# Moving the transposes of the prefix's modulation rows from one slot to three slots behind the group's last product

### Which function is being tuned?

```python
mod = jax.nn.silu(c) @ w_ada + b_ada
sh1, sc1, g1, sh2, sc2, g2 = jnp.split(mod[:, None, :], 6, axis=-1)
hn = rmsnorm(x, ln1_g) * (1.0 + sc1) + sh1
z = hn @ w_in
...                                   # four head groups A, B, C, D on z
mix = jnp.concatenate([o_a, o_b, o_c, o_d], axis=-1) @ w_out
x = x + g1 * mix
h2 = rmsnorm(x, ln2_g) * (1.0 + sc2) + sh2
x = x + g2 * (jnp.square(jax.nn.relu(h2 @ mlp_w1)) @ mlp_w2)
```

### Which lines change?

The step `modt` of the four prefix vectors, with the `modfin` steps that go with two of them, is put into the slot three behind the last product instead of one behind: slots 37, 49, 61 and 73 instead of 35, 47, 59 and 71. The copy `modrow` and all products keep their slots. The first product of the next vector stands two slots behind the last one, so it now comes ahead of the transposes.

```diff
         if n % MOD_UNITS == MOD_UNITS - 1:
             m = n // MOD_UNITS
             at(slot, ("modrow", m))
-            at(slot + 1, ("modt", m), *{4: [("modfin", 1)], 5: [("modfin", 2)]}.get(m, []))
+            at(slot + 3, ("modt", m), *{4: [("modfin", 1)], 5: [("modfin", 2)]}.get(m, []))
```

### What does the profiler show before the change?

One profiled execution on the slowest core, in us unless ns is written; L12 is line 12 of the kernel. 1 busy time (PEld: TensorE's weight loads), 2 busy tenths in 40 slices (PEclk: granted clock), 3 DMA queues, 4 the chain that ended last, 5 costly groups with the idle time before them and its releaser, 6 DMA issues.

```text
span 763.4 us, 12554 instructions; the slowest of 8 cores (750.3 to 763.4 us)
## 1 busy us (share of the span) xinstructions
PE 682.3 (89%) x4872; PEld 619.6 (81%) x4872; DVE 454.2 (60%) x917; ACT 379.9 (50%) x687; POOL 45.3 (6%) x45
## 2 busy tenths in 40 slices
PE   2559999999999999999899989568899999999995
PEld 0039888987888889889788988457789999999995
DVE  0065436847385695867759586765676666554552
ACT  0237634335544555555465554855565555544441
POOL 0300020001020201102011000000000000000001
PEclk9998999999999999999999998857888888899998
DMA  8875623272412213131131300111685555565551
GB/s 248 260 221 174 195 73 100 83 115 80 138 56 95 73 57 139 56 123 52 49 137 57 113 1 0 32 52 42 133 131 180 164 158 160 161 185 178 184 167 57
DMA packets 32166, 89.28 MB, mean 117 GB/s; under 512 B 4235, under 2 KB 12140, under 8 KB 31852
## 3 DMA queue, kind: packets, MB, share of 16 engines
q1 hardware_dynamic: 32108, 88.48, 39.6%
HBM read 86.46 MB, written 2.01 MB: 116 GB/s over the span
## 4 chain that ended last, share of the span: by engine, by line
PE 80%; ACT 5%; DMA 5%; DVE 5%; issue 4%; DVEq 0%; SPq 0%; ACTq 0%
PE bank L1417 21%; PE bank L1418 20%; PE bank L1419 20%; DMA raw<-w_ada_in 5%; PE bank L1602 4%; PE bank L1560 3%; PE mod_bank L1433 3%; PE bank L1547 2%; PE bank L1587 2%; PE bank L1529 1%; PE sum_bank L1451 1%; DVE left L1275 1%; PE bank L1504 1%; DMA raw<-w_strips_in 1%; DVE xcv L1045 1%
## 5 line engine op out<-in xcount | busy, mean ns | idle before, releaser
L1087 DVE TENSOR_TENSOR wring_l<-raw,wring_h 128x1024 fp32r<-128x1024 f32 x85 | 104.0, 1224 | 91.2 <-ACT wring_h L766 90.1
L766 ACT ACTIVATE wring_h<-raw 128x1024 fp32r<-128x1024 f32 x85 | 89.8, 1059 | 100.4 <-PE bank L1419 97.3
L1417 PE MATMUL bank<-h_h,wring_h 128*128 128x264 f32 (+1 forms) x424 | 130.8, 308 | 4.8 <-DVE h_l L1045 4.0
L1418 PE MATMUL bank<-h_h,wring_l 128*128 128x264 f32 (+1 forms) x424 | 128.7, 303 | 0.0
L1419 PE MATMUL bank<-h_l,wring_h 128*128 128x264 f32 (+1 forms) x424 | 128.5, 303 | 0.0
L1417 PE MATMUL bank<-wres_h,wring_h 128*128 128x264 f32 (+2 forms) x352 | 104.3, 296 | 0.0
L1418 PE MATMUL bank<-wres_h,wring_l 128*128 128x264 f32 (+2 forms) x352 | 102.9, 292 | 0.0
L1419 PE MATMUL bank<-wres_l,wring_h 128*128 128x264 f32 (+2 forms) x352 | 102.9, 292 | 0.0
L1417 PEld LDWEIGHTS bank<-h_h,wring_h 128*128 128x128 f32 x424 | 90.5, 213 | 7.0 <-issue 3.7
L1418 PEld LDWEIGHTS bank<-h_h,wring_l 128*128 128x128 f32 x424 | 90.5, 213 | 0.1
L1419 PEld LDWEIGHTS bank<-h_l,wring_h 128*128 128x128 f32 x424 | 90.4, 213 | 0.0
(11 more groups left out here) (229 smaller groups left out, 1335.4 us busy)
## 6 DMA issues: line engine op xcount, KB each, us to landing
raw<-w_in SPq DMA_DIRECT2D x64, 512.0 KB, 3.7
raw<-w_ada_in SPq DMA_DIRECT2D x44, 512.0 KB, 4.9
raw<-w_strips_in SPq DMA_DIRECT2D x17, 512.0 KB, 4.1
xin<-x_pre_in SPq DMA_DIRECT2D x7, 1024.0 KB, 6.6
raw<-w_out_in SPq DMA_DIRECT2D x8, 512.0 KB, 3.6
raw<-w_z_in SPq DMA_DIRECT2D x4, 400.0 KB, 4.0
xin<-x_own_in SPq DMA_DIRECT2D x1, 1328.0 KB, 14.7
xin<-x_res_in SPq DMA_DIRECT2D x1, 1056.0 KB, 7.1
```

What stands on the lines that cost most here:

```text
L766: act.activation(unit_halves(step)[0], raw[slot][:, 0:n], ACT.Copy).then_inc(w_hi, 1)
L1087: dve.tensor_tensor(lo, raw[slot][:, 0:n], hi.bitcast(F32), ALU.subtract).then_inc(raw_used, 1)
L1417: pe.matmul(out, w[0], x[0], start=first, stop=False)
L1418: pe.matmul(out, w[1], x[0], start=False, stop=False)
```

### How fast was the old version?

| | before |
|---|---|
| time, median of 3 runs (us) | 761.51 (757.12 to 764.47) |
| the profiled execution's time (us) | 765.41 |
| its span on the slowest core, core 4 (us) | 763.4 |
| PE busy | 682.3 us, 89% |
| DVE busy | 454.2 us, 60% |
| ACT busy | 379.9 us, 50% |
| POOL busy | 45.3 us, 6% |
| share of the chain that ended last: PE / "issue" | 80% / 4% |

### What did the forecast say?

TensorE, busy 89% of the prefix span, sets the time there; waits and slow products of 2.58 + 2.77 + 1.3 = 6.65 us, less 2.6 returning, give 4 us net; predicted 757.8 us, range 752 to 763.

### Did it help?

New time over old: 0.9917, so faster.

The kernel takes 757.41 us (median of 20 runs, 752.46 to 806.85) against 764.98 us (median of 20 runs, 757.12 to 780.44): ratio 0.9917 with a 95% interval of 0.989 to 0.9944, so it is faster by 0.83%, some 6.3 us of 761.51. The predicted 757.8 us lies 0.4 us from the median; the forecast gain of 3.7 us was too small.

The account below looks back on a forecast made before the run.

Parts of the forecast that it names:

- The cause: Prefix: TensorE waits for ScalarE's late copy of the rows, 2.58 us at the first pair and 2.77 at the third; both go.
- the prediction's own terms: Prefix: 2.58 + 2.77 + 1.3 = 6.65 us at most, less 2.6 us coming back, 4 us net.
- the sign: Whole kernel: 757.8 us, so faster; chances: faster by over 1% 0.10, within 1% 0.86, slower by over 1% 0.04.
- What came back: Next slot's product with the values: about 1.3 us of each wait returns, 2.6 us in all, ScalarE and VectorE being as late.
- the moved transposes themselves: Prefix, two slots later: the transposes and the vectors' late use cost nothing, the vectors being read only after the prefix.
- The slow stretch behind a wait: Behind the first wait only: products 0.22 us apart instead of 0.12, costing some 1.3 us more.
- The way to the other side: Next products: the lag is passed on whole and a wait slows products in both places, 761.5 + 1.3, about 763 us.

### Why was the prediction right, and which terms were mis-sized?

**The cause stands.** The kernel is faster because TensorE no longer waits, twice in the prefix, for ScalarE's copy of the modulation rows: 2.58 and 2.76 us of idle time on each core. Moving only the two transposes that waited gave a ratio of 0.9883 (0.984 to 0.9925) to the kernel before; moving only the two that did not gave 0.9991 (0.9948 to 1.0034); leaving all four in place but letting them read a constant gave 0.9925 (0.9892 to 0.9958). The rows come late because ScalarE's copy stands in its queue behind three tiles of the next block's input, for which ScalarE itself waits on VectorE. On core 4 of the kernel before, the first copy ends at 230.14 us, and the transposes begin 0.1 us later:

```profile
227.91 0.91 ACT L801 ACTIVATE h_h<-xin,modT 128x256 fp32r<-128x256 f32 x2 [1.46 <-DVE xin L1045]
229.36 0.51 ACT L801 ACTIVATE h_h<-xin,modT 128x256 fp32r<-128x256 f32 x1 [0.55 <-DVE xin L1045]
229.78 0.36 ACT L758 ACTIVATE mrow<-mod_bank 128x256 f32<-128x256 f32 x1
```

**The close hit is luck.** The forecast of 757.8 us was counted from 761.51 us, the median of three runs of the kernel before; over 20 runs that median is 764.98. It lies 0.4 us from the measured 757.41 because the start was taken 3.5 us too low and the gain, 3.7 us, too small. The measured gain of 6.3 us has an interval of 4.3 to 8.4 (0.56% to 1.1% of 761.5), and neither 3.7 us nor the 4 us to which the prediction's own terms add up lies in it. What was right is the cause, the sign and the range.

**What came back was less than forecast.** The prediction let 1.3 us of each wait return at the next product with the values, since ScalarE and VectorE are as late as before. It does return at just that product, but as 0.6 and 1.0 us, at VectorE's copy of `aT`: in the first place, on core 4, that copy ends 3.4 us after TensorE came to where it used to wait, and a projection product of 24 matmuls fills most of that time. Of 5.3 us, 3.7 are kept there. Another 0.3 us go in the last prefix block, where moving the pair without a wait makes TensorE stand twice for 0.4 us; the prediction let the moved transposes themselves cost nothing, and that step was wrong, if small. From the second sum of squares of the first prefix block to the long wait of TensorE near the prefix's end, the cores that ran at nearly full clock throughout took 278.3 us before and 274.9 us after: 3.4 us. So this term of the sum, 2.6 us, measured 1.9.

**The slow stretch behind a wait was counted from one core.** The prediction added 1.3 us once, behind the first wait, because core 4 of the first profile showed it there. In that profile five of eight cores have it behind the first wait, and none behind the second; in a second profile of the unchanged kernel four have it behind the first and five behind the second. It is a granted clock of 0.5, and costs some 1.4 us, or some 2.6 us on three of these cores. As a mean over the eight cores that makes 1.0 us in the first profile and 2.0 us in the second, so 1.3 is no miss that these profiles show, only a term that changes from execution to execution. Without the waits no core of any profile has such a stretch at these two places. Others remain, behind the 0.8 us waits, in both kernels, and scatter too. So the mean of that part of the prefix over the eight cores moves more than the waits alone: 280.0 us in the first profile of the kernel before and 282.5 in the second, 276.0 with the full change and 276.1 with only the two waiting transposes moved. That is 4 to 6.4 us. How much of the gap between 4 forecast and 6.3 measured each term makes is not shown more closely than this.

The slow stretch is the clock, as its rows say: 0.50 over the 3.2 us behind a wait, 1.00 before it, products 0.21 us apart in place of 0.12. The Trainium skill's page "TensorE: Matmul & The Clock Gate" (Part 1: The HAM clock gate) has matmuls start N columns divided by 1.2 GHz apart at the lower level, from which an estimate for 256 columns is 213 ns; the trace agrees with 0.21 us.

**What is not the change's.** In the first two profiles the time behind the prefix also fell, from 292.7 to 295.4 us (cores 0 to 3) to 288.9 to 292.9 us. Four further profiles, two with the waits and two without, show means of 294 to 298 us in no order by the waits. Each of their cores, and each core of the first profile of before, has stretches at a granted clock of 0.81 behind the prefix; the profile of after has none on any core. That this part belongs to the execution and not to the kernel is what these profiles say; with one profile of the full change it can't be excluded that some tenths of a per cent lie there.

**The way to the other side**, that the lag is passed on whole and slows the products in both places, did not come: the waits that return, 0.6 and 1.0 us, are followed by full clock on every core of the profile after, and the same places by full clock on every core of the two other kernels without the old waits.

### What carries over to other kernels?

Where one engine waits for a small result of another that is early in its consumers' order but late in its producer's, move the consumer behind the next large piece of independent work; look in the producer's queue for what stands ahead of the result, and take from the bare wait what the next operand of the engines that are late will claim back (here 1.6 of 5.3 us). Move only the places that wait: the two that did not gained nothing and cost 0.3 us. And read a wait on TensorE on all cores, since the slow stretch behind it comes on some of them and not on others.

### What was not expected of the hardware?

A wait of 2.6 to 2.8 us in an otherwise full TensorE was followed by about 3 us at half clock (0.50) on some cores and by none on others of the same execution: behind the second wait on five of eight cores in two profiles, on none in a third. It also came about 2 us behind waits of only 0.8 us, in all kernels, as a rule for some 1.4 us more. And the granted clock of the long products behind the prefix lay between 0.82 and 0.98 from profile to profile, and with it, in the main, the time behind the prefix between 289 and 304 us, a wider spread than the change's gain. Much of this comes from stretches of TensorE at 0.81, mostly 8 to 19 us long and nearly alike on neighbouring cores (0 and 1, 2 and 3, and so on), which came and went while it was full and were missing on all eight cores of one profile.
